# Shift and reciprocal of a head pair in one instruction each, with the first expert slot and the first neighbourhood tiles moved

## The chip, the cores and the metric

One core of a Trainium2 chip runs the whole program in one launch. The metric is the time of one execution on the device in microseconds. Fewer is better. TensorE (PE in the rows, PEld for its weight loads), VectorE (DVE), ScalarE (ACT), GpSimd (POOL) and SyncE (SP, which here only issues transfers) each run their own program and meet through semaphores.

## What is computed

Five layers over 512 tokens of width 1024, all in float32 up to the last one: a gated convolution mixer, an attention b (16 heads, a per-query selection of keys as a bias), an attention c (16 heads, low-rank queries and keys), the gated convolution again, and a block that has a neighbourhood attention (8 heads) beside a gating branch, and then a PEER layer: product-key routing to 16 of 16384 experts per head, and their outputs. The softmax that the change touches and the routing are, in the reference:

```
s_loc = jnp.where(band_mask, einsum(q_r, k_b) * scale + bias, NEG_INF)
p = softmax(concatenate([s_loc, s_ctx], axis=-1))
o = einsum(p[..., :band], v_b) + einsum(p[..., band:], v_ctx)

s = einsum('thpd,hpkd->thpk', q, sub_keys)
s_top, i_top = top_k(s, 16)
best_s, best_pos = top_k(cand_s, 16)
act = gelu(einsum('thkd,td->thk', expert_u[experts], xb))
```

Attentions b and c do `softmax(q k * scale + bias) v` per head, with queries seeing only their own and earlier chunks.

## The kernel before

Every engine's program is written out by hand, in an order that doesn't change at run time. A wait at the head of an instruction holds all that stands behind it on that engine.

**The attentions b and c** run over 32 steps. A step is a pair of heads (2s and 2s + 1) and one block of 128 queries. Four blocks of one pair make a window, and since later queries see more keys the four steps are 128, 256, 384 and 512 keys wide. TensorE makes the scores (`scores`, L777), turns the finished weights (`turn`, L785), multiplies them with the values (`values`, L797) and, once per window, turns the next queries and keys (L767); one step's scores are made before the turn of the step before. In b and c VectorE's step is `bias` for head one, `bias` for head two, `scale` for head one, `scale` for head two. `bias` adds the mask, takes the maximum (L1923, two instructions: the operation and the reading of its accumulator) and then makes the exponential's shift from it (L1927), after waiting for its own maximum. ScalarE's `exps` (L1383) waits for the shift of its head and sums as it goes. `scale` waits for that sum, takes the reciprocal (L1933) and scales the weights (L1934). ScalarE also moves the turned weights out of the banks (L1391), and the turned queries and keys (L1378, one move each), behind the exponentials of the step. Once per window VectorE multiplies an output (L1940) and subtracts a rounding (L1714). Attention c also has matmuls of the adaLN modulation between its steps 5 and 25 (L577, L584), for which VectorE copies a row (L1987) and adds a column (L1992) every third step.

**The neighbourhood attention** has 16 such steps, all 512 wide, with lines L1031 and L1033 (scores), L1040 (turn), L1056 (values) on TensorE, L2064, L2069, L2048 and L2049 on VectorE (the same four as above) and L1486, L1493 (exponential and move) on ScalarE. Its values for a block need two tiles of shifted rows, `D_V`, which SyncE loads from DRAM with eight transfers (L511), two per block. The first `values` waits for all eight. POOL prepares the later heads' bias and waits for the shifts of the earlier ones before it loads over them.

**The experts.** `key_scores` makes 16 groups of product-key scores, group after group in eight banks; ScalarE copies each out (L1540), and VectorE's `routing` starts as soon as four are out. The hidden units of the experts then come in 32 slots of weights through a ring of two. A slot is split into two bfloat16 parts: the high part by ScalarE (`split_hi`, L1529), the low part by POOL (L2398), then TensorE multiplies with three products (L1084 to L1086). The first slot's high part stands in ScalarE's program inside `key_scores`, behind copy 11 (counted from 0). Before its work on slot 11 is complete TensorE turns the chosen experts (`turn_choices`, L1077), which needs the routing to be finished. ScalarE takes an exponential for the routing (L1593) between slots 9 and 10, and waits for VectorE there.

Of the kernel before, what the change touches and what calls it, by code (L numbers as in the profile page):

```python
# [124 lines left out]
def build(nc, wstream, cols_d, const_d, rows_d, pos_d, x_d, ctx_d, rpb_d, ws_d, out_d):  # L125
# [10 lines left out]
    with ExitStack() as ctx:  # L136
# [188 lines left out]
        class Attention:  # L325
# [23 lines left out]

            def row_scale(self, n):  # L350

                h, qt = self.place(n)
                return small[:, 128 + 16 * qt + h:129 + 16 * qt + h]

# [121 lines left out]
        def _(sp):  # L476
# [12 lines left out]
            for n, (name, m) in enumerate(LOADS):  # L489
# [15 lines left out]
                if (name, m) == ("d_pb", 0):  # L505
                    sp.wait_ge(signal("n_rows_out"), 16)
                    sp.wait_ge(signal("parts_used"), CHUNK["d_pa"])
                    rows_ = v_rows.rearrange("(r c) n -> r c n", r=8)
                    for qt in range(NT):
                        for part in range(2):  # L510
                            sp.dma_start(D_V[:, 2 * qt + part, :],  # L511
                                         rows_[4 * part:4 * part + 4, KEY_COL[qt]:KEY_COL[qt] + 32, :])\
                                .then_inc(signal("n_windows_in"), 16)

# [40 lines left out]
        def _(pe):  # L555
# [10 lines left out]
            def modulation(m, b, ks=range(KT)):  # L566

                n = AT["ada", m]
                if ks[0] == 0:
                    begin_slot(n % 2, n // 2)  # L570
                    pe.wait_ge(signal("silu_c"), 1)
                    if m:
                        pe.wait_ge(signal("ada_taken"), m)
# [27 lines left out]
            def norm(tag):  # L601
# [6 lines left out]
                if tag == "a0":  # L608
                    for k in range(3):
                        pe.wait_ge(signal("opening_added"), k + 1)  # L610
                        token_sums(x[:, k, :], k == 0, False)
                    pe.wait_ge(signal("opening_added"), 4)
                else:
                    pe.wait_ge(signal("norm_added"), turn)
                    token_sums(x[:, 0, :], True, False)
# [395 lines left out]
            def neighbourhood():  # L1011

                shifted, scored = signal("n_shifted"), signal("n_scored")
# [212 lines left out]
        def _(act):  # L1226
# [4 lines left out]
            def tables():  # L1231

                act.wait_ge(signal("angles"), 4)
                for j in range(4):
                    n = 32 if j < 2 else 16
                    act.activation(trig[:, j, :, 0:n], trig[:, j, :, 0:n], ACT.Sin).then_inc(signal("turned_angles"), 1)

# [132 lines left out]
            def attention(a):  # L1370
# [108 lines left out]
            def neighbourhood():  # L1479
# [3 lines left out]
                def exps(n):  # L1483
                    st, j = na_st[:, n // 4 % 2], n % 4
                    act.wait_ge(shifted, n + 1)
                    act.activation(D_P[:, j, :], D_P[:, j, :], ACT.Exp, scale=0.125,  # L1486
# [138 lines left out]
            norm("a0")  # L1625
            act.activation(silu_c, col("c", 0, 16), ACT.Silu).then_inc(signal("silu_c"), 1)
            conv_in("a_in0")
# [55 lines left out]
        def _(dve):  # L1683
# [227 lines left out]
            def attention(a, modulated=()):  # L1911
# [5 lines left out]
                def bias(n):  # L1917
# [3 lines left out]
                    if n >= 4:  # L1921
# [8 lines left out]
                def scale(n):  # L1930
# [14 lines left out]
                for s in range(-1, a.steps):  # L1945
# [9 lines left out]
                    if s < a.steps - 1:  # L1955
                        bias(2 * s + 2)
                        bias(2 * s + 3)
                        scale(2 * s + 2)
                        scale(2 * s + 3)
                rest_o(KT - 2)  # L1960
# [79 lines left out]
            def neighbourhood():  # L2040
                scored, shifted, weighed = signal("n_scored"), signal("n_shifted"), signal("n_weighed")
                turned, summed, taken = signal("n_p_turned"), signal("n_summed"), signal("n_o_taken")
                bias_made, scaled = signal("n_bias"), signal("n_scaled")

                def scale(n):
                    st, j = na_st[:, n // 4 % 2], n % 4
                    dve.wait_ge(weighed, n + 1)
                    order(v.reciprocal(st[:, 5, j:j + 1], st[:, 3, j:j + 1]))  # L2048
                    v.tensor_scalar(D_P[:, j, :], D_P[:, j, :], st[:, 5, j:j + 1], None, ALU.mult).then_inc(scaled, 1)  # L2049

# [5 lines left out]
                def bias(n):  # L2056
# [5 lines left out]
                    if n >= 4:  # L2062
                        dve.wait_ge(turned, n - 3)
                    order(v.tensor_tensor_reduce(out=D_P[:, j, :].rearrange("p (a k) -> p a k", a=2),  # L2064
                                                 in0=bank[:, n % 3, :].rearrange("p (a k) -> p a k", a=2),
                                                 in1=D_BLOCKS[:, 0:at + 1:at, :], scale=1.0,
                                                 scalar=-3.0e38, op0=ALU.add, op1=ALU.max,
                                                 accum_out=st[:, 0, j:j + 1]))
                    v.tensor_scalar(st[:, 2, j:j + 1], st[:, 0, j:j + 1], -0.125, None,  # L2069
                                    ALU.mult).then_inc(shifted, 1)  # L2070

# [9 lines left out]
                for s in range(-1, last):  # L2081
# [7 lines left out]
                    if s + 1 < last:  # L2089
                        bias(2 * s + 2)  # L2090
                        bias(2 * s + 3)
                        scale(2 * s + 2)
                        scale(2 * s + 3)
                finish(3)
# [161 lines left out]
            for k in range(4):  # L2256
                dve.wait_ge(signal("norm_squared"), k + 5)
                v.tensor_tensor(squares[:, k, :], squares[:, k, :], squares[:, k + 4, :], ALU.add)\
                    .then_inc(signal("opening_added"), 1)
# [3 lines left out]
            dve.wait_ge(signal("turned_angles"), 4)  # L2263
            for part in range(2):
# [76 lines left out]
        def _(pool):  # L2341
# [24 lines left out]
            def neighbourhood_bias():  # L2366

                bias_made, shifted, g = signal("n_bias"), signal("n_shifted"), nc.gpsimd
                pool.wait_ge(signal("n_mask_in"), 24 * 16)
# [210 lines left out]
```

## Time and profile before

| | |
|---|---|
| median of 3 runs | 3208.28 us (3207.35 to 3209.14) |
| the profiled execution | 3210.21 us, its span 3208.4 us |
| TensorE busy | 3088.7 us (96%) |
| VectorE busy | 1676.8 us (52%) |
| ScalarE busy | 944.3 us (29%) |
| POOL busy | 1502.0 us (47%) |
| chain that ended last | PE 83%, DVE 11%, ACT 3% |

TensorE is busy nearly all the time, so the table tells little about a change that hardly touches it. What counts is each stage in which it waits. In the rows a time is given in us from the start of the span; "idle before" names what ended an engine's pause. The clock of TensorE is given as a share of its full 2.4 GHz; 0.5 is 1.2 GHz.

### The profile page before, as it was taken

The numbers are of one execution on the slowest core, as the hardware profiler recorded it, in microseconds if no ns is written. First come the engines' busy times: TensorE is split into PE (matmuls) and PEld (weight loads), VectorE is DVE, ScalarE is ACT, GpSimd is POOL, SyncE is SP. The second block draws the span as 40 slices with busy tenths as digits, with TensorE's granted clock in tenths as the row PEclk, the third lists the DMA queues.
The fourth block names the chain that finished last, engine by engine and source line by source line (L and its number), as shares of the span: only waits on it lengthen the run. The fifth ranks groups of instructions, "written<-read, shape, count | busy, mean of one in ns | idle before, by whom it ended". The sixth has DMA issues, their size and how long they took to land.

```text
span 3208.4 us, 40231 instructions
## 1 busy us (share of the span) xinstructions
PE 3088.7 (96%) x15372; PEld 2027.0 (63%) x15516; DVE 1676.8 (52%) x3462; ACT 944.3 (29%) x1464; POOL 1502.0 (47%) x788
## 2 busy tenths in 40 slices
PE   8999998898999999997998999999999999999998
PEld 6888785687677877885776444666655444444444
DVE  6433698548754341007424998444441255556664
ACT  2001225424641011115122223333333322222222
POOL 4664469755035664565556333333333333333331
PEclk9998999999999999998999999999999999999999
DMA  3222122123323222221223344444444656655551
GB/s 142 105 83 105 55 103 54 40 82 114 128 103 114 96 99 105 92 105 47 79 105 132 131 157 157 168 187 196 193 179 190 226 206 209 209 207 200 196 195 65
DMA packets 139832, 429.99 MB, mean 134 GB/s; under 512 B 8640, under 2 KB 79424, under 8 KB 116544
## 3 DMA queue, kind: packets, MB, share of 16 engines
q1 hardware_dynamic: 125216, 353.40, 30.9%
q10 hardware_dynamic: 7200, 68.68, 5.1%
q0 software_dynamic: 7296, 6.31, 0.8%
q8 instruction: 76, 1.25, 0.2%
q14 instruction: 44, 0.36, 0.0%
HBM read 358.10 MB, written 73.40 MB: 134 GB/s over the span
## 4 chain that ended last, share of the span: by engine, by line
PE 83%; DVE 11%; ACT 3%; issue 2%; DMA 1%; POOL 0%; SPq 0%; ACTq 0%; DVEq 0%; POOLq 0%
PE bank L1084 14%; PE bank L1085 14%; PE bank L1086 14%; PE bank L1107 4%; PE bank L653 4%; PE bank L648 4%; PE bank L649 4%; PE bank L676 3%; PE bank L681 3%; PE bank L677 3%; PE bank L907 3%; PE bank L902 3%; PE bank L903 3%; ACT work L1383 1%; DVE hF L1728 1%
## 5 line engine op out<-in xcount | busy, mean ns | idle before, releaser
L2398 POOL TENSOR_TENSOR work<-ring,work 128x4096 bf16<-128x4096 f32 x64 | 531.1, 8298 | 905.0 <-ACT work L1529 905.0
L1085 PE MATMUL bank<-work 128*128 128x512 bf16 x2004 | 761.2, 380 | 11.3 <-POOL work L2398 9.1
L1084 PE MATMUL bank<-work 128*128 128x512 bf16 x2005 | 761.7, 380 | 5.8 <-DVE work L2236 2.8
L1086 PE MATMUL bank<-work 128*128 128x512 bf16 x1991 | 756.1, 380 | 2.3
L2422 POOL CAST w_parts<-ring 128x1024 fp32r<-128x1024 f32 (+3 forms) x212 | 233.2, 1100 | 657.5 <-DMA ring<-in_wstream 156.7
L2424 POOL TENSOR_TENSOR w_parts<-ring,w_parts 128x1024 fp32r<-128x1024 f32 (+3 forms) x212 | 515.7, 2433 | 17.0
L2236 DVE TENSOR_TENSOR work<-hF,work 128x512 bf16<-128x512 f32 x128 | 307.7, 2404 | 253.0 <-ACT work L1613 249.9
L1084 PEld LDWEIGHTS bank<-work 128*128 128x128 bf16 x2048 | 200.8, 98 | 246.9 <-issue 14.0
L1086 PEld LDWEIGHTS bank<-work 128*128 128x128 bf16 x2048 | 200.8, 98 | 242.9 <-issue 2.2
L1085 PEld LDWEIGHTS bank<-work 128*128 128x128 bf16 x2048 | 200.7, 98 | 235.5 <-issue 1.7
L1529 ACT ACTIVATE work<-ring 128x4096 bf16<-128x4096 f32 x64 | 231.5, 3617 | 207.4 <-PE bank L1086 179.8
L2213 DVE TENSOR_SCALAR work<-const,work 128x128 f32<-128x128 f32 x512 | 142.3, 354 | 237.1 <-PE bank L1107 231.2
L1573 ACT ACTIVATE hF<-bank 128x512 f32<-128x512 f32 x128 | 76.4, 597 | 448.0 <-PE bank L1086 447.8
L648 PE MATMUL bank<-h_parts,w_parts 128*128 128x512 f32 x512 | 201.7, 394 | 1.6 <-ACT h_parts L1271 1.6
L649 PE MATMUL bank<-h_parts,w_parts 128*128 128x512 f32 x512 | 200.6, 392 | 0.0
L1613 ACT ACTIVATE work<-hF 128x512 bf16<-128x512 f32 x128 | 76.7, 622 | 274.5 <-DVE hF L2240 273.8
L2240 DVE TENSOR_TENSOR hF<-hF,work 128x512 f32<-128x512 f32 x128 | 86.3, 695 | 110.9 <-DMA work<-gates 110.9
L1107 PEld LDWEIGHTS bank<-work 128*128 128x128 f32 x1024 | 124.4, 192 | 9.2
L653 PE MATMUL bank<-h_parts,w_parts 128*128 128x512 f32 x512 | 128.9, 391 | 0.7
L1107 PE MATMUL bank<-work 128*128 128x128 f32 x1024 | 124.6, 275 | 0.0
L698 PE MATMUL bank<-w_parts,b_rounded 128*128 128x512 f32 (+3 forms) x320 | 116.9, 372 | 0.7 <-ACT work L1367 0.7
L699 PE MATMUL bank<-w_parts,b_rounded 128*128 128x512 f32 (+3 forms) x320 | 116.5, 371 | 0.0
(341 smaller groups left out, 4967.9 us busy)
## 6 DMA issues: line engine op xcount, KB each, us to landing
ring<-in_wstream SPq DMA_DIRECT2D x128, 2048.0 KB, 7.7
hidden<-hF ACTq DMA_DIRECT2D x32, 1024.0 KB, 3.9
gates<-work ACTq DMA_DIRECT2D x16, 2048.0 KB, 8.3
hF<-hidden SPq DMA_DIRECT2D x32, 1024.0 KB, 6.7
work<-gates SPq DMA_DIRECT2D x32, 1024.0 KB, 10.1
rpb_tiles<-in_rpb POOLq DMA_DIRECT2D x192, 16.0 KB, 2.5
work<-rpb_tiles POOLq DMA_DIRECT2D x24, 128.0 KB, 4.1
ring<-in_wstream SPq DMA_DIRECT2D x5, 512.0 KB, 3.9
```

Source lines behind the costliest of these rows:

```text
L648: pe.matmul(out, w[0][:, k, :], h_parts[:, 0, k, :], start=(k == 0), stop=False)
L649: pe.matmul(out, w[1][:, k, :], h_parts[:, 0, k, :], start=False, stop=False)
L653: mm = pe.matmul(out, w[0][:, k, :], h_parts[:, 1, k, :], start=False, stop=(k == KT - 1))
L1084: pe.matmul(out, a(0), b(0), start=(start and k == 0), stop=False)
L1085: pe.matmul(out, a(0), b(1), start=False, stop=False)
L1086: mm = pe.matmul(out, a(1), b(0), start=False, stop=(stop and k == n - 1))
L1107: mm = pe.matmul(bank[:, 4 + b, t * P:(t + 1) * P], G_B[:, j // 2, 4 * b + t, :], G_A[:, j // 2, 4 * b + t, :], start=True, stop=True)
L1529: act.activation(SPLIT[:, p, 0, :], ring[:, p, :], ACT.Copy).then_inc(signal("split_hi"), 1)
L2236: v.tensor_tensor(W[:, 4 * p + j, 1, :], hF[:, 4 * p + j, :], W[:, 4 * p + j, 0, :], ALU.subtract).then_inc(w_lo, 1)
L2398: nc.gpsimd.tensor_tensor(SPLIT[:, p, 1, :], ring[:, p, :], SPLIT[:, p, 0, :], ALU.subtract).then_inc(lo, 1)
L2422: g.tensor_copy(parts[0], source).then_inc(hi, 1)
L2424: g.tensor_tensor(parts[1], source, parts[0], ALU.subtract).then_inc(made, 1)
```

## The change

It has four parts.

1. In attentions b, c and the neighbourhood, the two shifts of a pair become one instruction over two columns (`shift`), placed behind both biases; the two reciprocals become one, placed in front of both scalings. So ScalarE's `exps` waits for the pair's shift, and `scale` waits for the pair's two exponentials. In b and c the shift takes the two row scales as an input; it was a TENSOR_SCALAR with one of them as a scalar. TensorE and POOL, which waited for the neighbourhood's shifts, wait for its maxima.
2. `split_hi` of the first expert slot goes from behind copy 11 to behind copy 2.
3. The two window tiles of the first block get a signal of their own; the first `values` waits for two transfers and the second for the other six.
4. Signals are merged: the tables' and the modulation input's into one, the opening's squares and the later ones into one.

```
     def exps(n):
-        act.wait_ge(shifted, n + 1)
+        act.wait_ge(shifted, n // 2 + 1)
...
-                    dve.wait_ge(biased, n + 1)
-                    v.tensor_scalar(a.nm[:, u, j:j + 1], a.mx[:, u, j:j + 1], a.row_scale(n), -1.0,
-                                    ALU.mult, ALU.mult).then_inc(shifted, 1)
+                def shift(s):
+                    n = 2 * s
+                    dve.wait_ge(biased, n + 2)
+                    v.scalar_tensor_tensor(out=a.nm[:, u, j:j + 2], in0=a.mx[:, u, j:j + 2], scalar=-1.0,
+                                           in1=a.row_scale(n, 2), op0=ALU.mult, op1=ALU.mult).then_inc(shifted, 1)
...
-                    dve.wait_ge(weighed, n + 1)
-                    order(v.reciprocal(a.rcp[:, u, j:j + 1], a.sum[:, u, j:j + 1]))
-                    v.tensor_scalar(a.p[:, j, 0:size], a.p[:, j, 0:size], a.rcp[:, u, j:j + 1], None,
-                                    ALU.mult).then_inc(scaled, 1)
+                    dve.wait_ge(weighed, n + 2)
+                    order(v.reciprocal(a.rcp[:, u, j:j + 2], a.sum[:, u, j:j + 2]))
+                    for i in range(j, j + 2):
+                        v.tensor_scalar(a.p[:, i, 0:size], a.p[:, i, 0:size], a.rcp[:, u, i:i + 1], None,
+                                        ALU.mult).then_inc(scaled, 1)
...
-                    pe.wait_ge(shifted, n - 2)
+                    pe.wait_ge(signal("n_biased"), n - 2)
...
                     if s == 0:
-                        pe.wait_ge(signal("n_windows_in"), 8 * 16)
+                        pe.wait_ge(signal("n_first_windows_in"), 2 * 16)
+                    if s == 1:
+                        pe.wait_ge(signal("n_windows_in"), 6 * 16)
...
-                    if g == 11:
+                    if g == 2:
                         split_hi(0, 0)
```

VectorE in attention b, one 384-wide step behind an output's product, before. "ISA" is the bias with its maximum, "ISA small" the reading of the accumulator, and the brackets name the signals waited for:

```order
L1923 ISA work,small<-bank,work 128x384 [waits b_p_turned,b_scored]
L1923 ISA small 128x1
L1927 TENSOR_SCALAR small<-small 128x1 [waits b_biased]
L1923 ISA work,small<-bank,work 128x384 [waits b_p_turned,b_scored]
L1923 ISA small 128x1
L1927 TENSOR_SCALAR small<-small 128x1 [waits b_biased]
L1933 RECIPROCAL small<-small 128x1 [waits b_weighed]
L1934 TENSOR_SCALAR work<-work,small 128x384 [waits dve_own_order]
L1933 RECIPROCAL small<-small 128x1 [waits b_weighed]
L1934 TENSOR_SCALAR work<-work,small 128x384 [waits dve_own_order]
```

The same step in the changed kernel:

```order
L1925 ISA work,small<-bank,work 128x384 [waits b_p_turned,b_scored]
L1925 ISA small 128x1
L1925 ISA work,small<-bank,work 128x384 [waits b_p_turned,b_scored]
L1925 ISA small 128x1
L1933 SCALAR_TENSOR_TENSOR small<-small 128x2 [waits b_biased]
L1940 RECIPROCAL small<-small 128x2 [waits b_weighed]
L1942 TENSOR_SCALAR work<-work,small 128x384 [waits dve_own_order]
L1942 TENSOR_SCALAR work<-work,small 128x384
```

The first shift has left the place between the two biases, and both scalings now stand behind the wait for both sums (b_weighed) at the one reciprocal.

ScalarE in the key scores, from the first copy on, before:

```order
L1540 ACTIVATE work<-bank 128x512 [waits ks_ready,stage_over]
L1540 ACTIVATE work<-bank 128x512 [waits ks_ready] x11
L1529 ACTIVATE work<-ring 128x4096 [waits slot_full0]
L1540 ACTIVATE work<-bank 128x512 [waits ks_ready] x3
L1540 ACTIVATE work<-bank 128x512 [waits slot_used1]
L1529 ACTIVATE work<-ring 128x4096 [waits slot_full1]
```

And changed:

```order
L1542 ACTIVATE work<-bank 128x512 [waits ks_ready,stage_over]
L1542 ACTIVATE work<-bank 128x512 [waits ks_ready] x2
L1531 ACTIVATE work<-ring 128x4096 [waits slot_full0]
L1542 ACTIVATE work<-bank 128x512 [waits ks_ready] x12
L1542 ACTIVATE work<-bank 128x512 [waits slot_used1]
L1531 ACTIVATE work<-ring 128x4096 [waits slot_full1]
```

The split of the slot in the ring (its only 128x4096 row at this place) has passed nine copies.

## Rows read from the trace of the kernel before

**Rows 1.** Windows: stretch, us, busy of PE, PEld, DVE, ACT, POOL, PE clock, DMA, GB/s
```profile
503.00:608.00 105.00, 89.00 (x645) 57.67 (x646) 87.78 (x334) 78.20 (x215) 95.57 (x170) 0.91 0.15 28
810.00:926.00 116.00, 110.06 (x857) 73.51 (x857) 86.54 (x319) 78.03 (x211) 7.16 (x4) 0.99 0.35 128
1446.00:1532.00 86.00, 67.41 (x559) 49.35 (x558) 65.47 (x185) 46.99 (x105) 40.82 (x40) 0.90 0.13 44
```

**Rows 2.** Groups of VectorE by shape, 526 to 590: busy us, mean ns, idle before
```profile
L1927 DVE TENSOR_SCALAR small<-small 128x1 f32<-128x1 f32 x43 | 9.2, 214 | 1.5
L1923 DVE CUSTOM_DVE_ANT_0 work<-bank,work 128x512 f32<-128x512 f32 x12 | 8.2, 682 | 0.0
L1933 DVE RECIPROCAL small<-small 128x1 f32<-128x1 f32 x42 | 6.9, 164 | 4.8 <-ACT work L1383 2.5
L1934 DVE TENSOR_SCALAR work<-work,small 128x512 f32<-128x512 f32 x12 | 5.9, 488 | 0.4
...
L1923 DVE CUSTOM_DVE_ANT_0 work<-bank,work 128x128 f32<-128x128 f32 x11 | 3.1, 282 | 0.0
L1934 DVE TENSOR_SCALAR work<-work,small 128x128 f32<-128x128 f32 x10 | 3.0, 296 | 0.4
```

**Rows 3.** Timeline of VectorE in attention b: start, us, instruction, count
```profile
562.16 0.68 DVE L1923 CUSTOM_DVE_ANT_0 work<-bank,work 128x512 f32<-128x512 f32 x1
...
564.93 0.16 DVE L1933 RECIPROCAL small<-small 128x1 f32<-128x1 f32 x1 [0.17 <-ACT work L1383]
...
586.29 0.68 DVE L1923 CUSTOM_DVE_ANT_0 work<-bank,work 128x512 f32<-128x512 f32 x1
```

**Rows 4.** Timeline of ScalarE, same stretch
```profile
563.14 0.81 ACT L1383 ACTIVATE work<-work,small 128x512 f32<-128x512 f32 x1
```

**Rows 5.** Timeline of VectorE in attention c
```profile
840.20 0.69 DVE L1923 CUSTOM_DVE_ANT_0 work<-bank,work 128x512 f32<-128x512 f32 x1 [0.33 <-PE bank L777]
...
848.52 0.42 DVE L1923 CUSTOM_DVE_ANT_0 work<-bank,work 128x256 f32<-128x256 f32 x1 [0.99 <-PE bank L777]
...
856.29 0.69 DVE L1923 CUSTOM_DVE_ANT_0 work<-bank,work 128x512 f32<-128x512 f32 x1 [0.80 <-PE bank L777]
```

**Rows 6.** Timeline of TensorE in attention c
```profile
844.72 0.49 PE L777 MATMUL bank<-work 96*128 96x128 f32 x2 [0.26 <-ACT work L1378]
```

**Rows 7.** Timeline of VectorE in the neighbourhood attention
```profile
1471.87 0.69 DVE L2064 CUSTOM_DVE_ANT_1 work<-bank,work 128x512 f32<-128x512 f32 x1 [6.79 <-PE bank L1033]
...
1517.92 0.69 DVE L2064 CUSTOM_DVE_ANT_1 work<-bank,work 128x512 f32<-128x512 f32 x1
...
1521.13 0.68 DVE L2064 CUSTOM_DVE_ANT_1 work<-bank,work 128x512 f32<-128x512 f32 x1
```

**Rows 8.** Timeline of TensorE there
```profile
1467.86 0.45 PE L1056 MATMUL bank<-work 128*64 128x128 f32 x1 [5.45 <-DMA work<-v_rows]
```

**Rows 9.** Timeline of TensorE at the first expert slots
```profile
1746.42 0.63 PE L1085 MATMUL bank<-work 128*128 128x512 bf16 x1 [9.11 <-POOL work L2398]
...
1976.76 1.47 PE L1077 MATMUL bank<-const,work 128*128 128x128 f32 x12
```

**Rows 10.** Timeline of ScalarE in the key scores
```profile
1725.74 0.60 ACT L1540 ACTIVATE work<-bank 128x512 f32<-128x512 f32 x1 [0.30 <-PE bank L1185]
...
1734.27 3.61 ACT L1529 ACTIVATE work<-ring 128x4096 bf16<-128x4096 f32 x1
```

**Rows 11.** Timeline of POOL, second low half
```profile
1748.75 7.95 POOL L2398 TENSOR_TENSOR work<-ring,work 128x4096 bf16<-128x4096 f32 x1 [2.85 <-ACT work L1529]
```

**Rows 12.** Timeline of VectorE in the routing
```profile
1727.33 3.19 DVE L2133 MAX8 work<-work 128x8 f32<-128x128 f32 x16 [81.40 <-ACT work L1540]
...
1816.28 7.95 DVE L2173 TENSOR_SCALAR work<-work 128x128 f32<-128x128 f32 x1
...
1973.48 0.29 DVE L2197 TENSOR_TENSOR work<-work 128x128 f32<-128x128 f32 x1
```

**Rows 13.** Windows: attention b where scalings are slow
```profile
590.00:602.00 12.00, 9.36 (x59) 4.66 (x57) 11.09 (x30) 5.93 (x19) 11.74 (x14) 0.83 0.07 16
```

More of the change, by code:

```diff
@@ L512, in _ @@
                                          rows_[4 * part:4 * part + 4, KEY_COL[qt]:KEY_COL[qt] + 32, :])\
-                                .then_inc(signal("n_windows_in"), 16)
+                                .then_inc(signal("n_windows_in" if qt else "n_first_windows_in"), 16)
             def reload(v):
@@ L570, in modulation @@
                     begin_slot(n % 2, n // 2)
-                    pe.wait_ge(signal("silu_c"), 1)
+                    pe.wait_ge(signal("act_tables"), 5)
                     if m:
@@ L609, in norm @@
                     for k in range(3):
-                        pe.wait_ge(signal("opening_added"), k + 1)
+                        pe.wait_ge(signal("norm_added"), k + 1)
                         token_sums(x[:, k, :], k == 0, False)
-                    pe.wait_ge(signal("opening_added"), 4)
+                    pe.wait_ge(signal("norm_added"), 4)
                 else:
-                    pe.wait_ge(signal("norm_added"), turn)
+                    pe.wait_ge(signal("norm_added"), 4 + turn)
                     token_sums(x[:, 0, :], True, False)
@@ L1011, in neighbourhood @@
             def neighbourhood():
-                shifted, scored = signal("n_shifted"), signal("n_scored")
+                scored = signal("n_scored")
                 scaled, turned, moved = signal("n_scaled"), signal("n_p_turned"), signal("n_p_moved")
@@ L1625, in _ @@
             norm("a0")
-            act.activation(silu_c, col("c", 0, 16), ACT.Silu).then_inc(signal("silu_c"), 1)
+            act.activation(silu_c, col("c", 0, 16), ACT.Silu).then_inc(signal("act_tables"), 1)
             conv_in("a_in0")
@@ L1957, in attention @@
                         bias(2 * s + 3)
-                        scale(2 * s + 2)
-                        scale(2 * s + 3)
+                        shift(s + 1)
+                        scale(s + 1)
                 rest_o(KT - 2)
@@ L2042, in neighbourhood @@
                 turned, summed, taken = signal("n_p_turned"), signal("n_summed"), signal("n_o_taken")
-                bias_made, scaled = signal("n_bias"), signal("n_scaled")
+                bias_made, scaled, biased = signal("n_bias"), signal("n_scaled"), signal("n_biased")
                 def scale(n):
                     st, j = na_st[:, n // 4 % 2], n % 4
-                    dve.wait_ge(weighed, n + 1)
-                    order(v.reciprocal(st[:, 5, j:j + 1], st[:, 3, j:j + 1]))
-                    v.tensor_scalar(D_P[:, j, :], D_P[:, j, :], st[:, 5, j:j + 1], None, ALU.mult).then_inc(scaled, 1)
+                    dve.wait_ge(weighed, n + 2)
+                    order(v.reciprocal(st[:, 5, j:j + 2], st[:, 3, j:j + 2]))
+                    for i in range(j, j + 2):
+                        v.tensor_scalar(D_P[:, i, :], D_P[:, i, :], st[:, 5, i:i + 1], None, ALU.mult).then_inc(scaled, 1)
                 def finish(w):
@@ L2063, in bias, with shift @@
                         dve.wait_ge(turned, n - 3)
[L2064 to L2070, printed above, removed]
+                    v.tensor_tensor_reduce(out=D_P[:, j, :].rearrange("p (a k) -> p a k", a=2),
+                                           in0=bank[:, n % 3, :].rearrange("p (a k) -> p a k", a=2),
+                                           in1=D_BLOCKS[:, 0:at + 1:at, :], scale=1.0,
+                                           scalar=-3.0e38, op0=ALU.add, op1=ALU.max,
+                                           accum_out=st[:, 0, j:j + 1]).then_inc(biased, 1)
+                def shift(n):
+                    st, j = na_st[:, n // 4 % 2], n % 4
+                    dve.wait_ge(biased, n + 2)
+                    v.tensor_scalar(st[:, 2, j:j + 2], st[:, 0, j:j + 2], -0.125, None, ALU.mult).then_inc(shifted, 1)
                 def rest_branch(k, turn):
@@ L2091, in neighbourhood @@
                         bias(2 * s + 3)
+                        shift(2 * s + 2)
                         scale(2 * s + 2)
-                        scale(2 * s + 3)
                 finish(3)
@@ L2258, in _ @@
                 v.tensor_tensor(squares[:, k, :], squares[:, k, :], squares[:, k + 4, :], ALU.add)\
-                    .then_inc(signal("opening_added"), 1)
+                    .then_inc(signal("norm_added"), 1)
             norm("a0", lambda k: col("a_norm0", k))
@@ L2262, in _ @@
             dve.wait_ge(signal("rows_in"), 16)
-            dve.wait_ge(signal("turned_angles"), 4)
+            dve.wait_ge(signal("act_tables"), 4)
             for part in range(2):
@@ L2366, in neighbourhood_bias @@
             def neighbourhood_bias():
-                bias_made, shifted, g = signal("n_bias"), signal("n_shifted"), nc.gpsimd
+                bias_made, shifted, g = signal("n_bias"), signal("n_biased"), nc.gpsimd
                 pool.wait_ge(signal("n_mask_in"), 24 * 16)
```

12 lines of the change are left out of this document (7 added, 5 removed).

## The prediction

> **What bounds the kernel now.** I read the windows first, then VectorE's timeline inside the three attentions, then who waits in the key-score stage. TensorE is busy for 96% of the span, so a stage is only worth reading where it is not. In attention b it is busy 89.0 of 105 us, in attention c 110.1 of 116, in the neighbourhood attention 67.4 of 86, while VectorE is busy 88, 87 and 65 [rows 1]. In the first and third the end is set by a loop between VectorE and ScalarE: bias and maximum (L1923), shift (L1927), exponential on ScalarE (L1383), reciprocal and scaling (L1933, L1934), and only then the next pair's bias, since VectorE's program has them in that order. A window of b (four steps, widths 128 to 512) takes 12.07 us: the 512-wide bias starts at 562.16 and two windows later at 586.29 [rows 3]. In that step the first head's exponential starts at 563.14 [rows 4], beside the second head's bias (0.68 long, from about 563.0); the second reciprocal comes at 564.93 [rows 3].
>
> **The shift and reciprocal in pairs.** This takes away one shift and one reciprocal per pair: 0.214 us and 0.164 us long [rows 2], but about 0.1 of each is off the path, since bias and scaling follow on their heels. What it adds is order. (a) The one shift waits for both biases, so the first exponential starts a whole bias later: from 0.282 us at width 128 to 0.682 at 512 [rows 2], the other two evenly between, 1.93 per window. (b) The one reciprocal waits for both exponentials, so the first scaling, so far beside the second exponential, now lies behind it. Scaling takes 0.296 to 0.488 [rows 2], some 1.57 for the four; of each, about 0.08 overlaps the next instruction, which leaves 1.26. Together 3.2 us per window: 12.07 becomes 15.3. Nothing covers it: VectorE has no other work to put there, and TensorE's work of such a window (about 10.5) is shorter still. The first window of b is held by TensorE and gives some 0.4, seven give 3.2 each, and the end (a scaling and a bias late) 1.1: **b +23.7 us**. A two-input 128x2 shift has no row; the 128x1 ones cost 0.21. I take the same, with 0 to 0.1 more each as the bound (up to 3 us in b).
>
> The Trainium skill says otherwise ("VectorE: DVE Perf Modes", Rules for kernel authors): "Minimize op count, not sems". That would be a gain here, and it is a rival below.
>
> **The same in attention c.** A window takes 16.09 (840.20 to 856.29) because TensorE has adaLN matmuls to fill in [rows 5]. The 512-wide bias is followed by TensorE's second 128-wide score 4.52 later, after it waited for ScalarE's L1378 [rows 6]. That move stands behind the exponentials, which come a bias later (0.68): 5.2. From that score to the 256-wide bias TensorE needs 3.8 (844.72 to 848.52) [rows 5, 6]. Then VectorE's chain: 256 wide 2.5 + 0.7 and 0.6 for the output product, 384 wide 2.9 + 0.9, and one copy of an adaLN row in three steps of four (0.6). Sum 5.2 + 3.8 + 3.8 + 3.8 + 0.6 = 17.2, 1.1 above 16.09. Five windows have such filler: 5.5. The three without it lie between that and b's 3.2, I take 2 each: 6. The end adds 1. **c +12.5** (bounds 5, if filler hides all, and 25, if nothing is hidden).
>
> **The neighbourhood attention.** One step takes 3.21 (1517.92 to 1521.13) [rows 7]; the changed one waits for a second 512-wide bias (0.69) less the slack that the second exponential had (0.12), and for one scaling (0.41): +0.98. Where a step ends on ScalarE's rounding, only 0.57 of that shows. Thirteen steps from the fourth on: +11.7. Against that stands the split signal. TensorE waits 5.45 for the last of eight window loads (1467.86) [rows 8], and VectorE's bias starts at 1471.87 after 6.79 idle [rows 7]. With two loads enough, the first values go ahead and the other six are asked for one step later, when they have just landed. But the three steps before are longer by 1.1, 1.0 and 1.0: by chain the fourth bias starts at 1453.34 + 5.5 + 4.2 + 4.2 + 0.6, near 1467.9, 4.0 earlier than before and not 6.8. **Neighbourhood +7.6** (bounds +3 and +13). POOL's bias work waits for the maximum in place of the shift, 0.1 us earlier: nothing.
>
> **The first expert slot.** ScalarE's split of the first slot moves from behind the twelfth copy (1734.27) to behind the third (1725.74 + 0.5), 8.0 earlier [rows 10]. Its data are there, the load having been issued at about 1714.8. POOL's low half and TensorE's first product (1746.42, after 9.11 of waiting [rows 9]) follow 8.0 earlier, and the 5.4 us that TensorE then ran at half clock should go with the wait: 2.7 more, 10.7 in all. TensorE doesn't feel the late copies: it has eight banks and needs the fourth copy at about 1732.6, which comes by 1730.4. VectorE does. Its routing starts on the fourth copy, 1727.33 before, now 3.1 later [rows 12]. It ends at 1973.8, and TensorE turns the choices at 1976.76 [rows 9, 12]: 3.0 of slack, against 3.1 + 10.7 taken. So TensorE stops at that turn for about 10.8 us and **the gain is given back there**. On the way routing collides with POOL: 0.2 us of VectorE's work took 7.95 beside a low half [rows 12], and such places add to 48 us in the run shown. The low half at 1748.75 stays where it is, since it hangs on a load [rows 11], and the routing's first sort, which had just cleared it, now falls into it (+6.9). Walking on through the twelve low halves, the other eleven 10.7 earlier, I get 50 to 52 us in place of 48. So turn +0 to +2, and some of a half-clock stretch after the stop: **+2** (bounds -8 and +8).
>
> The Trainium skill says of this ("GPSIMD Engine Reference", 8. Key points) that the engine shares its SBUF interfaces with VectorE, "contention with DVE instructions in a 2-port perf mode or with two SBUF inputs". By that rule, the trace agrees: the delayed operations are of these kinds.
>
> The renamed signals (tables, added squares) count the same events in the same order: 0.
>
> **Sum.** 23.7 + 12.5 + 7.6 + 2 = 45.8. The profiled execution took 3210.21 (span 3208.4); 3256.0 would be its successor. The median of the runs is 3208.28, so 3254.
>
> **The rivals.**
> 1. *The clock falls in the attentions.* From 590 to 602, where TensorE waits for scalings that take longer than elsewhere, its clock is down to a mean of 0.83 [rows 13], which is full speed and then a stretch at the lower of its two levels, 1.2 in place of 2.4 GHz. With windows of 15.3 and steps of 4.2 such waits come in every window, around the 512-wide steps above all. At half clock its 2.6 us of the 128-wide step become 5.2 against a loop of 3.2: 2.1 late. In every second or in each window of b, and some in the neighbourhood: +8 to +20, 3262 to 3274.
> 2. *Routing does not hold.* If the collisions fall better, by 8 us or so (one of seven), the slot's gain stays: 3241 to 3246. For it: the phases are new; against: the slack was 3.0.
> 3. *TensorE covers more.* If half of (a) and (b) is hidden, for example in c: 3225 to 3238. Against it: VectorE's idle and ScalarE's in b are already the alternation itself.
> 4. *Faster.* Decided by whether VectorE's instruction count, and not its alternation with ScalarE, sets the window. If each pair costs 0.3 less (32 in b, 16 in the neighbourhood, 14 in all, c being TensorE's), the slot keeps its 10.7 and the signal its 4: 3179, and 3172 to 3195 around it. Against it: in b VectorE idles for a sixth of the time, and the new waits are in the code. The skill's rule above is this case.
> 5. *The change does not do what it says.* An order of exponential and scaling that stays as it is would leave the first two changes at zero; the instructions of the changed kernel show one shift and one reciprocal behind both biases, so this has no share of its own.
>
> **How the numbers follow.** Forecast 0.57, rival 1 0.20, rival 2 0.09, rival 3 0.07, rival 4 0.03, and 0.04 for over 3280 (longer small instructions, collisions). From 3237 to 3276 lie the forecast, rival 2, most of rival 1 and a little of rival 3: 0.8. About 0.2% (6.4 us) is what a measurement of this kernel tells from no change. Faster by more 0.03, within 0.02, slower 0.95.
>
> **What would show it.** Right: a window of b at 15.3, ScalarE's first exponential behind the second bias, VectorE waiting for ScalarE before each reciprocal; a window of c near 17.2; no wait for the window loads, steps of 4.2; some 8 us less than before between the last key score and the first expert product, and a wait of TensorE at the turn of the choices (L1077 before). Wrong: a window of b under 14, clock rows at 0.5 through the attentions, or no wait at the turn.

## The result, and the profile after

The changed kernel takes 3258.89 us (3256.4 to 3260.1, 4 runs) against 3207.82 of before in the same comparison: a ratio of 1.0155, 95% interval 1.0142 to 1.0168. The prediction was 3254, slower. The profiled execution took 3260.10, its span 3258.3, 49.9 us more than before's span.

The page of the changed kernel, its first two rows and the shares of the chain that ended last:

```profile
span 3258.3 us, 40072 instructions
...
PE 3100.7 (95%) x15372; PEld 2037.3 (63%) x15516; DVE 1641.5 (50%) x3302; ACT 941.0 (29%) x1464; POOL 1500.5 (46%) x788
...
PE 75%; DVE 18%; ACT 4%; issue 2%; POOL 0%; DMA 0%; ACTq 0%; SPq 0%; DVEq 0%; POOLq 0%
```

VectorE has 160 instructions fewer and 35 us less to do (1676.8 before), and its share of the last chain has gone from 11% to 18%. It does less and is waited for more.

The windows of the three attentions (stretch, us, busy of PE, PEld, DVE, ACT, POOL, PE clock, DMA share, GB/s), the successors of [rows 1]:

```profile
503.50:631.00 127.50, 94.72 (x641) 61.33 (x642) 73.03 (x270) 77.14 (x215) 94.64 (x170) 0.83 0.13 23
826.00:969.00 143.00, 127.04 (x892) 83.04 (x889) 77.94 (x284) 84.49 (x230) 7.20 (x4) 0.92 0.29 104
1490.00:1582.00 92.00, 65.76 (x554) 49.65 (x553) 57.70 (x153) 45.40 (x105) 39.12 (x40) 0.91 0.12 41
```

The 512-wide step of b in VectorE's timeline, which answers to [rows 3], and below it ScalarE's, which answers to [rows 4]:

```profile
559.62 0.68 DVE L1925 CUSTOM_DVE_ANT_0 work<-bank,work 128x512 f32<-128x512 f32 x1
...
560.23 0.68 DVE L1925 CUSTOM_DVE_ANT_0 work<-bank,work 128x512 f32<-128x512 f32 x1
...
560.95 0.16 DVE L1933 SCALAR_TENSOR_TENSOR small<-small 128x2 f32<-128x2 f32 x1
562.88 0.17 DVE L1940 RECIPROCAL small<-small 128x2 f32<-128x2 f32 x1 [1.77 <-ACT work L1385]
563.08 0.93 DVE L1942 TENSOR_SCALAR work<-work,small 128x512 f32<-128x512 f32 x2
563.93 0.28 DVE L1925 CUSTOM_DVE_ANT_0 work<-bank,work 128x128 f32<-128x128 f32 x1
```

```profile
561.15 0.81 ACT L1385 ACTIVATE work<-work,small 128x512 f32<-128x512 f32 x1 [0.93 <-DVE small L1933]
...
561.96 0.80 ACT L1385 ACTIVATE work<-work,small 128x512 f32<-128x512 f32 x1
```

The first exponential starts behind both biases, VectorE waits 1.77 for both exponentials (0.17 before), and only then scales. ScalarE itself waits 0.93 for the shift. The two engines take turns. The exponential starts 1.53 behind the first bias, where it was 0.98 [rows 3, 4]. That is 0.55 later and not a whole bias (0.68), since the shift that stood between the two biases has gone.

Where the 49.9 us came up: 0.5 stand before b, the rest between these marks (VectorE's biases, and TensorE's first key score L1185, now L1187):

| stretch | before | after | more |
|---|---|---|---|
| b, first to last bias | 504.77 to 602.89 | 505.24 to 625.23 | +21.9 |
| from there to c's first bias | to 801.37 | to 826.70 | +3.0 |
| c, first to last bias | to 918.92 | to 960.72 | +16.5 |
| from there to the neighbourhood's first | to 1453.34 | to 1497.23 | +2.1 |
| neighbourhood, first to last bias | to 1521.98 | to 1572.11 | +6.2 |
| from there to the key scores | to 1722.76 | to 1770.48 | -2.4 |
| key scores to the end | to 3208.4 | to 3258.3 | +2.2 |

The key scores are the place where something was gained. TensorE's timeline of the changed kernel, at the key scores' end and at the turn of the choices, against [rows 9]:

```profile
1770.48 14.56 PE L1187 MATMUL bank<-ring,work 128*128 128x128 f32 x128 [0.72 <-ACTq L255]
1786.00 0.38 PE L1087 MATMUL bank<-work 128*128 128x512 bf16 x1 [0.96 <-ACT work L1542]
...
2025.89 2.82 PE L1079 MATMUL bank<-const,work 128*128 128x128 f32 x12 [12.03 <-DVE work L2209]
2028.50 0.63 PE L1086 MATMUL bank<-work 128*128 128x512 bf16 x1
```

The wait of 9.11 is down to 0.96, and the product takes 0.38 where it took 0.63. At slot 2 ScalarE's split stands at 1807.78 against 1770.84 before: 36.9 later, where the key scores were 47.7 later. So 10.8 us were gained. At the turn TensorE waits 12.03, and starts 49.1 later than before. The chain that ended last, from the first split on (start, us, instruction):

```profile
1774.06 3.51 ACT work L1531
1778.15 3.20 DVE work L2145 x16
1781.38 4.28 DVE work L2148 x17
1785.68 4.28 DVE work L2152 x17
```

It follows VectorE's routing for some 250 us, up to the turn. Before, it went through TensorE's products here.

In three profiled executions below (the reciprocal alone, the first expert slot alone, and the scalings a step later with nothing paired) the index scores ahead of b run with TensorE's clock at 0.50 and all that follows comes some 17 us later; by their times single executions of most kernels, the kernel before among them, are like that, and medians and intervals hold them, so a size under 10 us is read below from the stages of the profiled executions.

### The profile page after: what moved, and what is told of

Same layout as the page of the kernel before. It is cut to its first block, busy times and chain, and to the rows that moved or that the text cites. A ratio compares the mean times of both kernels' runs of the same rounds, so it can differ in the third digit from the quotient of the medians.

```text
span 3258.3 us, 40072 instructions
## 1 busy us (share of the span) xinstructions
PE 3100.7 (95%) x15372; PEld 2037.3 (63%) x15516; DVE 1641.5 (50%) x3302; ACT 941.0 (29%) x1464; POOL 1500.5 (46%) x788
## 3 DMA queue, kind: packets, MB, share of 16 engines
q8 instruction: 76, 1.25, 0.2%
## 4 chain that ended last, share of the span: by engine, by line
PE 75%; DVE 18%; ACT 4%; issue 2%; POOL 0%; DMA 0%; ACTq 0%; SPq 0%; DVEq 0%; POOLq 0%
PE bank L1086 11%; PE bank L1087 11%; PE bank L1088 11%; PE bank L1109 4%; PE bank L653 3%; PE bank L648 3%; PE bank L649 3%; PE bank L676 3%; PE bank L681 3%; PE bank L677 3%; PE bank L907 3%; PE bank L902 3%; PE bank L903 3%; DVE work L2148 2%; DVE work L2200 1%
```

## The experiments

### The shift alone, the reciprocal alone

Base: the kernel before. The first run pairs the shifts, the second the reciprocals, each in b, c and the neighbourhood.

```
-  v.tensor_scalar(a.nm[:, u, j:j + 1], ...)                # in bias, twice a pair
+  dve.wait_ge(biased, n + 2)
+  v.scalar_tensor_tensor(out=a.nm[:, u, j:j + 2], ...)     # once, behind both
```

> Only the shifts are paired, in b, c and the neighbourhood; each reciprocal waits for its own head's exponential as before; no move of the expert slot or of the windows. My theory (term a of the prediction, the exponential starts one bias later): a window of b 13.7 to 14.0 in place of 12.07, b +14, c +8, neighbourhood +7, end 3234 to 3242. Rival (instruction count decides): 32 + 14 + 16 shifts of 0.1 to 0.2 us fewer, 3197 to 3206.

```
-  dve.wait_ge(weighed, n + 1)
-  order(v.reciprocal(a.rcp[:, u, j:j + 1], ...))           # twice a pair
+  dve.wait_ge(weighed, n + 2)
+  order(v.reciprocal(a.rcp[:, u, j:j + 2], ...))           # once, before both scalings
```

> Only the reciprocals are paired, in b, c and the neighbourhood; each shift follows its own bias as before; no move of the expert slot or of the windows. My theory (term b, the first scaling lies behind the second exponential): a window of b 12.9 to 13.3 in place of 12.07, b +8, c +3, neighbourhood +4, end 3220 to 3226. Rival (instruction count decides): 3199 to 3206. If this and the run with paired shifts add to less than the 50 us of the whole change, the rest comes from the two together.

Shifts paired: 3240.83, ratio 1.0114 (1.0085 to 1.0144), as expected. Reciprocals paired: 3232.54, ratio 1.0069 (1.0047 to 1.0092), more than the 3220 to 3226 expected. In its profiled execution b began 17.1 late and the last split stood 32.6 late, which leaves 15.5 for the pairing. Why its other executions (3231 to 3233) are higher than that isn't settled.

VectorE's timelines, the 512-wide bias of b and the one five windows later, of the change, of the paired shifts and of the paired reciprocals:

```profile
514.41 0.68 DVE L1925 CUSTOM_DVE_ANT_0 work<-bank,work 128x512 f32<-128x512 f32 x1
...
590.00 0.67 DVE L1925 CUSTOM_DVE_ANT_0 work<-bank,work 128x512 f32<-128x512 f32 x1
```

```profile
513.75 0.69 DVE L1923 CUSTOM_DVE_ANT_0 work<-bank,work 128x512 f32<-128x512 f32 x1 [0.31 <-PE bank L777]
...
584.43 0.68 DVE L1923 CUSTOM_DVE_ANT_0 work<-bank,work 128x512 f32<-128x512 f32 x1
```

```profile
530.74 0.69 DVE L1923 CUSTOM_DVE_ANT_0 work<-bank,work 128x512 f32<-128x512 f32 x1 [0.49 <-PE bank L777]
...
597.35 0.68 DVE L1923 CUSTOM_DVE_ANT_0 work<-bank,work 128x512 f32<-128x512 f32 x1
```

A window is a fifth of that: 15.12, 14.14 and 13.32, against 12.05 before (513.98 to 574.22). So the paired shift costs 2.1 and the paired reciprocal 1.3 a window, against 3.1 for both.

The 2.1 is not the late exponential alone. Two windows of the run with paired shifts, one with TensorE's clock below full and one at 1.00 (columns as in [rows 1]), and VectorE in the first of them:

```profile
541.90:556.47 14.57, 11.71 (x86) 7.76 (x86) 9.70 (x40) 9.59 (x28) 11.57 (x23) 0.88 0.13 27
556.47:570.00 13.53, 10.32 (x86) 6.79 (x86) 9.64 (x40) 9.59 (x28) 13.53 (x27) 1.00 0.16 32
```

```profile
549.76 0.42 DVE L1923 CUSTOM_DVE_ANT_0 work<-bank,work 128x256 f32<-128x256 f32 x1 [0.98 <-PE bank L777]
```

In the window at 0.88 VectorE waits 0.98 for a score of TensorE; in the one at 1.00 it waits for no score. So at full clock the late exponential costs 13.53 - 12.07 = 1.46. The windows with paired reciprocals all ran at 1.00 and cost 1.25 more than before (13.32 - 12.07). The one full-clock window of the change took 14.81 (529.80 to 544.61), 2.74 more than before, and 1.46 + 1.25 = 2.71. What the slower windows took beyond that came at a lower clock.

From first to last bias:

| | b | c | neighbourhood |
|---|---|---|---|
| before | 98.1 | 117.6 | 68.6 |
| shifts paired | +14.2 | +12.3 | +7.3 |
| reciprocals paired | +7.7 | +5.8 | +5.7 |
| the change | +21.9 | +16.5 | +6.2, with the window signal |

In b the sums agree (14.2 + 7.7), though with the clock in them. In c they don't (18.1 against 16.5), nor in the neighbourhood: 13.0 against the 10.1 and 10.4 by which pairing both lengthened it in two runs below. In c the shift alone cost 12.3, more than the 8 expected. Fewer instructions helped in neither run.

### The window signal alone

The window signal of the change, and its merged signals, which make room for it: without them the kernel runs out of signals and can't be built, so the window signal was not measured by itself.

```
-  if s == 0: pe.wait_ge(signal("n_windows_in"), 8 * 16)
+  if s == 0: pe.wait_ge(signal("n_first_windows_in"), 2 * 16)
+  if s == 1: pe.wait_ge(signal("n_windows_in"), 6 * 16)
```

> The kernel before with its own signal for the first two window loads, and with the merged signals of the change, which make room for it; attentions and expert slot as before. My theory: TensorE's 5.45 us wait for the window loads goes, VectorE's fourth step of the neighbourhood attention starts 4 to 7 us earlier, and all of it reaches the end: 3201 to 3204. Rival (the merged signals cost something, or another wait takes the place of this one): 3207 or more.

3205.87, ratio 0.9986 (0.9969 to 1.0002), not told from no change by its interval, and between the 3201 to 3204 expected and the rival's 3207. In the stages the neighbourhood took 65.1 in place of 68.6: -3.6. TensorE at the second block's values:

```profile
1465.27 0.29 PE L1058 MATMUL bank<-rs,work 128*64 128x128 f32 x1 [2.50 <-ACT work L1495]
```

A wait of 2.50 stands there in place of the 5.45. The row names ScalarE's move; the other wait at this place is the one for the six loads, and which of them ended it the row doesn't show. In the change itself no such wait stands at this place: its steps are longer. There VectorE's fourth step starts 14.2 behind the first, against 18.5 before.

### The first expert slot alone, and with the choices turned later

```
-  if g == 11: split_hi(0, 0)
+  if g == 2: split_hi(0, 0)
```

> The kernel before with the first expert slot's split behind the third copy and nothing else. My theory (the gain is given back at the turn of the choices): the first expert product comes some 8 us and the following slots some 11 us earlier after the last key score, VectorE's routing starts 3 us later, TensorE stands still at the turn of the choices for 10 us or more, and the end is within +-4 us of before: 3204 to 3212. Rival (routing is fast enough when the attentions are left alone): no wait at the turn, the 11 us stay, 3197.

3214.36, above the 3204 to 3212 expected; by its ratio, 1.0007 (0.9989 to 1.0025), not told from no change. The profiled execution is read against its own key scores (17.2 late, 1739.92). TensorE in it:

```profile
1755.22 0.38 PE L1084 MATMUL bank<-work 128*128 128x512 bf16 x1 [0.74 <-ACT work L1540]
...
1995.32 2.82 PE L1077 MATMUL bank<-const,work 128*128 128x128 f32 x12 [12.02 <-DVE work L2197]
```

At slot 2 it is 6.4 late, so 10.8 are gained; behind the turn it is 21.4 late, so all of it and 4 more are lost; at the last split it is 20.0 late, 2.8 more than at its key scores. The same gain, the same wait and the same loss as in the change, with attentions untouched.

The second run has the split, and the turn of the choices and the gates two slots later:

```
-  GATE_FROM, GATE_TO = 12, 28
+  GATE_FROM, GATE_TO = 14, 30
```

> The first expert slot's split behind the third copy, and the turn of the choices with the gates that need them two slots later (slots 14 to 29 in place of 12 to 27); attentions and windows as before. My theory (the first expert slot gains 11 us and the routing's end takes them back at the turn): with some 41 us more of slack no wait stands at the turn, and the gain reaches the end: 3196 to 3199. Rival (the gain is lost elsewhere, for example by the later copies or a slower low half): 3206 or more, with no wait at the turn either.

3201.57, ratio 0.9978 (0.9959 to 0.9997): a gain, but less than the 3196 to 3199 expected (the profiled execution took 3200.14). The turn starts with no wait in front of it:

```profile
2008.42 0.38 PE L1077 MATMUL bank<-const,work 128*128 128x128 f32 x2
```

The last split stands 9.7 earlier than before, and 10.7 earlier counted from the key scores, which come 1.0 later. The gain reaches the end once nobody waits for the routing. With the wait of 12.03 in the change, that shows where it went there.

### Scaling a step later: another order, paired and not

If the alternation is the cost, breaking it should pay. In b and c the scalings of a pair go behind the biases of the next, and TensorE's turn and ScalarE's moves go one step later.

```
+  bias(2 * s + 2); bias(2 * s + 3)      # loop s, VectorE
+  scale(2 * s); scale(2 * s + 1)
```

> Attentions b and c with nothing paired, but each pair's reciprocals and scalings one step later, behind the next pair's biases (TensorE's turn and values and ScalarE's moves of the turned weights one step later too); the rest as before. My theory (the alternation of VectorE and ScalarE sets the window, not what either has to do): VectorE no longer waits for exponentials, a window of b falls from 12.07 to 10.5 to 11.3 (TensorE's work), b -6 to -11, c 0 to -6: 3192 to 3202. Rival (VectorE's own work sets it): the same work in another order, within 2 us of before.

> The same order as in the run before it, but with the paired shift and reciprocal of the change in b, c and the neighbourhood (there in the change's own order). My theory: pairing costs only where the exponential and the scaling stand on the path; in this order b and c are within 3 us of the unpaired ones or faster, and what is left of the loss is the neighbourhood's 11 to 14 us: 3203 to 3216. Rival (pairing costs in any order): another 35 us on top, near 3240.

3264.84, ratio 1.0152 (1.0119 to 1.0185), and paired 3298.2, ratio 1.0286 (1.0249 to 1.0323). Both theories missed: b took 115.9 and c 152.2, far more than before. VectorE, unpaired:

```profile
560.44 0.56 DVE L1925 CUSTOM_DVE_ANT_0 work<-bank,work 128x384 f32<-128x384 f32 x1 [1.74 <-PE bank L785]
...
567.50 0.29 DVE L1925 CUSTOM_DVE_ANT_0 work<-bank,work 128x128 f32<-128x128 f32 x1 [0.97 <-PE bank L785]
```

```profile
566.83 0.84 PE L785 MATMUL bank<-const,work 128*128 128x128 f32 x6 [1.06 <-ACT rs L1392]
```

VectorE no longer waits for an exponential, but for TensorE's turn (L785), whose banks wait for ScalarE's moves (L1392 here), which stand behind two exponentials. One loop was exchanged for a longer one, 14.10 in the window from 563.68 to 577.78 with TensorE's clock at 0.88, and the exponential was still in it, so pairing cost again: b +7.7, c +8.7, neighbourhood +10.1.

Then ScalarE's moves went in front of its exponentials:

```
+  move(2 * s - 2); move(2 * s - 1)      # loop s, ScalarE
   exps(2 * s + 2); exps(2 * s + 3)
```

> As the run with the scalings one step later and nothing paired, but ScalarE moves the turned weights of the step before in front of its exponentials. Background: in that run a window of b took 14.10 us and not less than 12.07; VectorE no longer waited for exponentials, but its bias waited for TensorE's turn, which waited for ScalarE's move, which stood behind two exponentials. My theory: with the moves in front, the turn is free early and a window falls to TensorE's work, 10.5 to 11.5 us; b -4 to -11, c 0 to -6, end 3192 to 3204. Rival (the turn itself, which VectorE's next bias needs, is on the path whatever ScalarE does): a window at 13 or more, end above 3225.

> The same with the paired shift and reciprocal in b, c (this order) and in the neighbourhood (the change's order). My theory: pairing costs the bias's length wherever the loop runs through the exponential, and nothing where it doesn't; if the loop in this order runs through bias, turn and scaling alone, b and c are within 4 us of the unpaired ones and the neighbourhood adds 10 to 14 us: 12 +-4 above the run before it. Rival (pairing costs in any order, as it did with the moves behind, 33 us): 30 or more above it.

3243.23, ratio 1.0093 (1.0058 to 1.0128), and paired 3258.77, ratio 1.0142 (1.0105 to 1.0178). The first theory fell: b took 105.0 and c 144.4, in place of 98.1 and 117.6. For the paired run the end, 15.5 above the unpaired one, lies in the 12 +-4 expected, but by luck: b was 9.8 shorter and c 9.0 longer than unpaired, both outside the 4 us of the theory, and the neighbourhood 10.4 longer. VectorE in b, paired:

```profile
562.32 0.69 DVE L1928 CUSTOM_DVE_ANT_0 work<-bank,work 128x512 f32<-128x512 f32 x1 [0.17 <-PE bank L785]
...
563.74 0.16 DVE L1943 RECIPROCAL small<-small 128x2 f32<-128x2 f32 x1
...
574.17 0.69 DVE L1928 CUSTOM_DVE_ANT_0 work<-bank,work 128x512 f32<-128x512 f32 x1 [0.17 <-PE bank L785]
```

A window of 11.86 with paired instructions, 12.05 in the kernel before; b as a whole 95.2, and 105.0 unpaired in the same order. There the reciprocal has no wait in front of it. Much of the 9.8 between the two came with TensorE's clock, which averaged 0.83 in the unpaired b and 0.97 in the paired one. But two windows of the unpaired b ran at 1.00 throughout, and took 12.41 and 12.33 (columns as in [rows 1]):

```profile
544.67:557.08 12.41, 11.27 (x85) 7.15 (x84) 10.25 (x44) 10.18 (x28) 9.44 (x19) 1.00 0.15 25
557.08:569.41 12.33, 11.23 (x85) 7.14 (x84) 10.22 (x43) 10.17 (x28) 12.33 (x25) 1.00 0.19 33
```

At equal clock pairing saved some 0.5 a window. So in a loop that doesn't run through the exponential, fewer instructions did help, in one execution of each kernel. Why c loses 27 to 36 in this order wasn't tried.

### Together

The split, the window signal and the later gates, with nothing paired:

> The kernel before with what the experiments showed to pay: split of the first expert slot behind the third copy, choices turned and gates begun two slots later, own signal for the first two window loads (merged signals make room); nothing paired. If the two gains add, -9.7 and -3.6: 3195 (3193 to 3198). If one hides the other (both stand before the routing, and an earlier key score could only move everything): the same sum; a loss of one of them gives 3198 to 3205.

3197.1, ratio 0.9955 (0.9934 to 0.9975), as expected. Its neighbourhood is 3.4 shorter, its last split stands 10.7 earlier counted from the key scores, and 12.4 earlier in all. The two gains add in their stages, and this median is the lowest of all, though its interval overlaps with that of the split and the later gates alone. Two versions of it were run as well, one with the later scaling in b and c, one with it in b alone and paired there:

> That kernel with the order of the run of moves first in b and c as well, nothing paired. The gains lie in different stages and should add: the time of the combination, plus or minus what the moves-first order gives by itself. If that order gains 4 to 15, 3180 to 3191; if it loses, this one loses by the same amount.

> The combination of split, windows and gates two slots later (3197.1), and in attention b alone the paired shift and reciprocal with the scalings one step later and ScalarE's moves in front; c and the neighbourhood as in the kernel before. My theory, from the run with the same b, in which b was 3.0 us shorter than in the kernel before (first bias to last): a window of b 11.9 in place of 12.07, end 3191 to 3197, 2 to 4 us under the combination. Rival (the 3.0 us were the clock of that one execution; TensorE's clock in b falls as in the unpaired run, whose b was 6.8 longer than before): 3198 to 3206.

3230.4 (1.0056, 1.0038 to 1.0074), so the order's loss adds as well (33.3 here, 34.5 by itself); and 3197.99 (0.9969, 0.9949 to 0.9989), not in the 3191 to 3197 expected and no better than without it. Its windows are 11.86 again, but the last one, in which POOL makes weight parts, takes 16.57 against 15.75 in the kernel before, and b ends as long as before (97.8).

## Why the prediction held, point by point

**The direction and the mechanism.** Both held: an exponential behind the second bias and a scaling behind the second exponential. The end is 4.9 above the forecast and within its range.

**b, +23.7.** (Its terms, 0.4, seven times 3.2 and 1.1, add to 23.9.) Measured +21.9 from first to last bias, and +3.0 up to c's first, of which other runs with an unchanged b show between -1 and +2. A window cost 3.07 more where I had 3.2, but two errors in it work against each other. Term (b), 1.26, measured 1.25. Term (a), 1.93, measured 1.46 at full clock. In a full-clock window the four first exponentials start 0.15, 0.29, 0.42 and 0.56 later behind their biases, 1.42 in all: each time some 0.13 less than the length of the bias, since the first shift has left the place between the two biases, a saving that I put at nothing. The clock of rival 1 then gave back most of that. So the size of b is right in part by luck. The bound of 0 to 0.1 for a two-column shift was not needed: the 128x2 one takes 0.16, less than the 0.21 of the 128x1.

**c, +12.5: the term that was mis-sized.** It is +16.5, and +18.6 with the stretch to the neighbourhood, inside my bounds of 5 and 25. I had 1.1 for each of five windows with adaLN matmuls. Three of the five (16.72, 16.57, 16.97) gave 0.5 to 0.9, one took 18.54 with TensorE's clock at 0.74 for 5 us of it, and the last took 20.92, 4.8 more than before. In the last the clock fell too, to 0.66 from 928.55 to 933.55, as it did from 876 to 881 in the window of 18.54; and VectorE meets POOL's weight parts. How the 4.8 divides between the two was not measured. VectorE and POOL in the changed kernel:

```profile
931.32 3.30 DVE L1942 TENSOR_SCALAR work<-work,small 128x128 f32<-128x128 f32 x2
...
935.94 1.52 DVE L1933 SCALAR_TENSOR_TENSOR small<-small 128x2 f32<-128x2 f32 x1
```

```profile
931.20 2.36 POOL L2436 TENSOR_TENSOR w_parts<-ring,w_parts 128x1024 fp32r<-128x1024 f32 x1
...
934.62 2.82 POOL L2436 TENSOR_TENSOR w_parts<-ring,w_parts 128x1024 fp32r<-128x1024 f32 x1
```

Two 128-wide scalings took 3.30, usually 0.48, and the shift 1.52, usually 0.16. Before, the same parts (895.01 to 902.34) fell on a window of the usual 16.09: what they cost was covered. The Trainium skill ("GPSIMD Engine Reference", 8. Key points) tells of the shared interfaces and of the VectorE instructions that collide; by that rule, these rows agree. What I didn't do is to walk the changed timing past this POOL work, as I had for the routing. The same work cost b too: the window it falls into took 15.75 before, beside windows of 12.07, and 19.55 in the change (590.00 to 609.55), beside windows of some 15.

**The neighbourhood, +7.6.** Measured +6.2. The fourth step came 4.3 nearer to the first (I had 4.0), and the twelve steps from its first bias to the last one cost +10.6 (I had 11.7 for thirteen).

**The first expert slot, +2.** This is the step that the runs bear out best. Gained 10.8 (10.7 forecast), routing begins 3.1 later against the key scores (3.1), TensorE waits 12.03 at the turn (10.8), and behind it stands at half clock: 0.63 a product in the row above. Key scores to the end: +2.2.

**Not forecast.** Between the neighbourhood and the key scores 2.4 us were won, and nothing in the change touches that stretch. The windows behind TensorE's wait for the rounded outputs (`d_rounded`), before and changed (columns as in [rows 1]), point to the clock:

```profile
1577.70:1584.50 6.80, 5.94 (x14) 4.16 (x14) 2.67 (x5) 0.63 (x1) 0.41 (x1) 0.50 0.00 0
```

```profile
1629.70:1636.50 6.80, 6.78 (x30) 5.62 (x31) 1.44 (x2) 0.64 (x1) 3.44 (x2) 1.00 0.00 0
```

Before, TensorE ran 6.8 us at half clock there, 3.4 us of work lost; in the change it kept full clock, behind a wait of 3.25 where there had been one of 2.47. Why the clock stayed up isn't known. The +3.0 between b and c goes the other way: the mean clock of that stretch is 0.96, and was 0.98.

**The rivals.** The first, that TensorE's clock falls in the attentions, came true as a mechanism, and at a smaller price than its +8 to +20 on top: the mean clock in b is 0.83 (0.91 before), and a window with the clock at 0.84 and 0.82 in ten of its 15 us took 15.45 (559.62 to 575.07), the one at 1.00 throughout 14.81 (529.80 to 544.61): 0.6 apart, not the 2.1 of the rival. TensorE had some time to spare in windows of 15 us. In c it cost more, nearly 2 us in the window of 18.54. The rival of routing that doesn't hold fell at the 12.03. The one by instruction count fell: the Trainium skill ("VectorE: DVE Perf Modes", Rules for kernel authors) says "Minimize op count, not sems", and here 160 instructions fewer came with 50 us more. Where the rule does hold is seen in b with the moves first, where no reciprocal waited and pairing saved some 0.5 a window at equal clock.

## What to carry to other kernels

Before merging two small instructions into one, look at what each released: the merged one waits for the later input and releases at the later time, and if the engines alternate, each operation that it now stands behind is paid. Price it from rows as length times steps, and take off the small instruction that leaves the path: at full clock it took 2.74 us a window here, where 3.2 were worked out without that. Then ask whether the other engine's longer waits bring its clock down. A gain ahead of a long side chain is kept only if that chain has the slack: find who waits for it, and move that wait (here two slots later) together with the gain.

## What I hadn't expected

- The two-column shift with two inputs took 0.16 us, the one-column one with a scalar 0.21. They are different operations; in the neighbourhood attention, where the shift stayed a TENSOR_SCALAR, one column took 0.15 and two took 0.17.
- At full clock the two parts of the pairing add in a window of b (1.46 + 1.25 and 2.74), though they share one loop.
- A small instruction can take what POOL's takes: a 128x2 shift 1.52 us beside a POOL operation of 2.82.
- Taking VectorE's wait for the exponential away made b 18 us longer. With ScalarE's moves in front 11 of them went, so most of it was the longer loop through the turned weights' banks; TensorE's clock was lower as well (0.79 in b, then 0.83).
